# The experts' side work on TensorE: other chunks for the scattered blocks, gathered pieces and transposed selections

**Trace summary.** One profiled execution on the slowest core, in us unless ns is written; L12 is line 12 of the kernel. 1 busy time (PEld: TensorE's weight loads), 2 busy tenths in 40 slices (PEclk: granted clock), 3 DMA queues, 4 the chain that ended last, 5 costly groups with the idle time before them and its releaser, 6 DMA issues.

```text
span 1305.7 us, 16253 instructions
## 1 busy us (share of the span) xinstructions
PE 1251.8 (96%) x6018; PEld 985.1 (75%) x6018; DVE 1134.4 (87%) x1039; ACT 967.7 (74%) x998; POOL 66.6 (5%) x49
## 2 busy tenths in 40 slices
PE   9998999999988999999999999999999999999995
PEld 7987888888976786777777777777777777777763
DVE  6776654557788999999999999999999999999997
ACT  5766433345767787888888888888888888888884
POOL 2000510005100110000000000000000000000000
PEclk8998999998998999999999999999999999999998
DMA  9733565553342999999999999999999999999992
GB/s 349 292 130 126 190 212 191 192 192 132 129 161 97 344 349 383 378 394 426 399 414 421 407 395 382 421 405 417 418 409 385 398 405 421 420 408 404 427 411 88
DMA packets 59765, 421.78 MB, mean 323 GB/s; under 512 B 6896, under 2 KB 7056, under 8 KB 9504
## 3 DMA queue, kind: packets, MB, share of 16 engines
q1 hardware_dynamic: 57440, 413.16, 79.7%
q0 software_dynamic: 1856, 7.37, 1.6%
q10 hardware_dynamic: 384, 0.13, 0.0%
HBM read 418.02 MB, written 2.62 MB: 322 GB/s over the span
## 4 chain that ended last, share of the span: by engine, by line
PE 67%; DVE 18%; ACT 7%; DMA 5%; issue 3%; POOL 0%; SPq 0%; DVEq 0%; POOLq 0%; ACTq 0%
PE ps L1648 14%; PE ps L1650 14%; PE ps L1649 14%; DVE rest L1025 12%; PE ps L1887 5%; PE ps L1885 5%; ACT head L625 4%; DMA stage<-units 4%; PE ps L1935 2%; PE ps L1933 2%; PE ps L1903 2%; DMA xa<-x 2%; PE ps L1895 1%; PE ps L2024 1%; PE ps L1741 1%
## 5 line engine op out<-in xcount | busy, mean ns | idle before, releaser
L1025 DVE TENSOR_TENSOR rest<-stage,head 128x2048 fp32r<-128x2048 f32 x391 | 897.9, 2321 | 27.9 <-ACT head L625 27.7
L625 ACT ACTIVATE head<-stage 128x2048 fp32r<-128x2048 f32 x391 | 740.7, 1912 | 37.6 <-PE ps L1650 18.5
L1648 PE MATMUL ps<-head,hT_head 128*128 128x512 f32 x312 | 122.6, 393 | 0.0
L1650 PE MATMUL ps<-head,hT_rest 128*128 128x512 f32 x312 | 122.2, 392 | 0.0
L1649 PE MATMUL ps<-rest,hT_head 128*128 128x512 f32 x312 | 121.9, 391 | 0.0
L1648 PE MATMUL ps<-head,xT_head 128*128 128x512 f32 x240 | 96.2, 401 | 1.6 <-DVE xT_rest L1212 1.0
L693 ACT ACTIVATE hT_head<-ps 128x256 fp32r<-128x256 f32 (+1 forms) x67 | 27.9, 417 | 92.6 <-PE ps L1903 91.9
L1650 PE MATMUL ps<-head,xT_rest 128*128 128x512 f32 x240 | 94.5, 394 | 0.0
L1649 PE MATMUL ps<-rest,xT_head 128*128 128x512 f32 x240 | 94.5, 394 | 0.0
L1885 PE MATMUL ps<-head,xg_even 128*128 128x512 f32 x224 | 91.2, 407 | 0.0
L1648 PE MATMUL ps<-head,xg_even 128*128 128x512 f32 x224 | 90.4, 404 | 0.0
(11 more groups left out here) (286 smaller groups left out, 2040.1 us busy)
## 6 DMA issues: line engine op xcount, KB each, us to landing
stage<-units SPq DMA_DIRECT2D x391, 1024.0 KB, 7.2
ln_rows<-ln_g POOLq DMA_DIRECT2D x4, 512.0 KB, 6.7
ln_rows<-ln_b POOLq DMA_DIRECT2D x4, 512.0 KB, 9.9
rel_bias_by_distance<-rb_rows POOLq DMA_DIRECT2D x1, 1536.0 KB, 10.8
xT_in<-x_channels SPq DMA_DIRECT2D x2, 512.0 KB, 6.8
xa<-x SPq DMA_DIRECT2D x1, 1024.0 KB, 20.9
bias<-rel_bias_by_distance POOLq DMA_DIRECT2D x1, 1024.0 KB, 11.6
out<-xa SPq DMA_DIRECT2D x4, 256.0 KB, 2.0
```

Of the source, the lines that this page charges most:

```text
L625: act.activation(head_of(k), stage[:, k % STAGE_SLOTS, :], ACT.Copy).then_inc(head_ready, 1)
L1025: dve.tensor_tensor(rest[:, k % STAGE_SLOTS, :], stage[:, k % STAGE_SLOTS, :], head_of(k).bitcast(F32), ALU.subtract).then_inc(rest_ready, 1)
L1648: pe.matmul(dst, lhs_head, rhs_head, start=start, stop=False, skip_group_check=True)
L1650: return pe.matmul(dst, lhs_rest, rhs_head, start=False, stop=stop, skip_group_check=True)
```

**Old kernel.**

- median of 3 runs: 1307.71 us
- lowest and highest: 1303.23 and 1308.04 us
- the profiled execution, its own time: 1307.51 us
- its span: 1305.7 us
- PE busy: 1251.8 us (96%)
- DVE busy: 1134.4 us (87%)
- ACT busy: 967.7 us (74%)
- PE's share of the chain that ended last: 67%
- HBM read: 418.02 MB, 322 GB/s over the span

**Computes.**

```python
def moe_swiglu(x, router_w, w_gate, w_up, w_down):
    ...
    logits = (xf @ router_w).astype(jnp.float32)
    top_vals, top_idx = lax.top_k(logits, TOP_K)
    top_w = jax.nn.softmax(top_vals, axis=-1)
    comb = jnp.sum(jax.nn.one_hot(top_idx, N_EXPERTS, dtype=jnp.float32) * top_w[..., None], axis=1)
    out = jnp.zeros((b * s, d), jnp.float32)
    for e in range(N_EXPERTS):
        ye = swiglu(xf, w_gate[e], w_up[e], w_down[e]).astype(jnp.float32)
        out = out + comb[:, e:e + 1] * ye
```

**Patch.** The side work is put into other iterations, and into every second one where the experts alternate: iterations in which the down is a heavy chunk's and the next gate and up a light one's. A block took four iterations in a row, now every second of eight. The eight pieces of a set took four iterations in a row (two in each); now they take six iterations over a stretch of eleven, with one or two in each (the set of experts 2 and 3: four iterations in a stretch of six). The transposes of the selections come earlier, which needs four buffers `selT` in place of two. TensorE's waits for the PSUM banks 6 and 7 are derived from the table: each use waits for the one before it in the same bank. `block_bank` swaps the two banks of the blocks. The number of matmuls and their sizes stay.

```diff
-TURN_SEL = {9: 0, 10: 1}
+SELECT = {2: 1, 10: 2}
+GATHER = {3: [(1, 0), (1, 1), (1, 2)], 4: [(1, 3), (1, 4), (1, 5)], 5: [(1, 6), (1, 7)]}
+GATHER.update({13: [(2, 0), (2, 1)], 15: [(2, 2), (2, 3)], 17: [(2, 4), (2, 5)], 18: [(2, 6), (2, 7)]})
+TURN_SEL, WEIGH = {6: 0, 8: 1}, {9: 0}
 for _n in range(1, PAIRS):
-    TURN_SEL[START[2 * _n + 1] - 4] = 2 * _n
-    TURN_SEL[START[2 * _n + 1] + 4] = 2 * _n + 1
-WEIGH = {11: 0}
-for _n in range(1, PAIRS):
-    WEIGH[START[2 * _n + 1] + 5] = _n
-SELECT = {2: 1}
-GATHER = {3: [(1, 0), (1, 1), (1, 2)], 4: [(1, 3), (1, 4), (1, 5)], 5: [(1, 6), (1, 7)]}
-for _at, _n in WEIGH.items():
+    _at = START[2 * _n]
+    TURN_SEL.update({_at - 2: 2 * _n, _at: 2 * _n + 1})
+    WEIGH[_at + 7] = _n
     if _n + 2 < len(SETS):
-        SELECT[_at + 1] = _n + 2
-        for _k in range(0, KD, 2):
-            GATHER[_at + 2 + _k // 2] = [(_n + 2, _k), (_n + 2, _k + 1)]
+        SELECT[_at + 8] = _n + 2
+        _at = END[2 * _n - 1] + 1
+        GATHER.update({_at: [(_n + 2, 0), (_n + 2, 1)], _at + 10: [(_n + 2, 6), (_n + 2, 7)]})
+        GATHER.update({_at + 2 * _k - 2: [(_n + 2, _k)] for _k in range(2, 6)})
...
-SCATTER = {END[_e] + 2 + _b: (_e, _b) for _e in range(EXPERTS - 2) for _b in range(BLOCKS)}
+SCATTER = {END[_e] + 2 + _e % 2 + 2 * _b: (_e, _b) for _e in range(EXPERTS - 2) for _b in range(BLOCKS)}
...
-        selT = sb("selT", [P, 2, SEQ], F32R)
+        selT = sb("selT", [P, 4, SEQ], F32R)
...
+        def block_bank(b):
+
+            return 7 - b % 2
+
+        last_use, prior = {}, {}
+        for c in range(MOE_CHUNKS):
+            uses = [(block_bank(SCATTER[c][1]), "block", SCATTER[c])] if c in SCATTER else []
+            uses += [(6, "turn", (TURN_SEL[c],))] if c in TURN_SEL else []
+            uses += [(7, "weigh", (WEIGH[c],))] if c in WEIGH else []
+            uses += [(piece_bank(*piece), "piece", piece) for piece in GATHER.get(c, ())]
+            for bank, kind, which in uses:
+                prior[kind, which] = last_use.get(bank)
+                last_use[bank] = kind, which
...
             def scatter(again, e, b):
 
                 i, h = divmod(b, 2)
-                n = again * ADDS + BLOCKS * e + b
                 pe.wait_ge(selT_ready, again * EXPERTS + e + 1)
-                pieces_done(again, 2 + e // 2)
-                if n > 1:
-                    pe.wait_ge(added, n - 1)
+                bank_free(again, "block", e, b)
```

More of the change, by code:

```diff
@@ L893, in take_selT @@
                 act.wait_ge(selT_ps, again * EXPERTS + e + 1)
-                act.activation(selT[:, e % 2, :], ps[:, 6, 0:SEQ], ACT.Copy).then_inc(selT_ready, 1)
+                act.activation(selT[:, e % 4, :], ps[:, 6, 0:SEQ], ACT.Copy).then_inc(selT_ready, 1)
             def experts(again):
@@ L1515, in add_tokens @@
                 dve.wait_ge(scattered, again * ADDS + BLOCKS * e + b + 1)
-                dve.tensor_tensor(xa[:, i, cols], ps[:, 6 + b % 2, :], xa[:, i, cols], ALU.add).then_inc(added, 1)
+                dve.tensor_tensor(xa[:, i, cols], ps[:, block_bank(b), :], xa[:, i, cols], ALU.add).then_inc(added, 1)
             def take_back():
@@ L2033, in pieces_done, with bank_free @@
                     pe.wait_ge(xg_gained_act, gained_act_of(again, s, k))
+            def bank_free(again, kind, *which):
+                earlier = prior[kind, which]
+                if earlier is None:
+                    if again:
+                        pieces_done(again, 0)
+                    return
+                kind, which = earlier
+                if kind == "block":
+                    e, b = which
+                    pe.wait_ge(added, again * ADDS + BLOCKS * e + b + 1)
+                elif kind == "turn":
+                    pe.wait_ge(selT_ready, again * EXPERTS + which[0] + 1)
+                elif kind == "weigh":
+                    pe.wait_ge(slot_w_ready, again * PAIRS + which[0] + 1)
+                else:
+                    pieces_done(again, *which)
             def gather_later(again, s, k):
                 pe.wait_ge(sel_ready, again * len(SETS) + s + 1)
[L2038 to L2044, removed]
+                bank_free(again, "piece", s, k)
                 if again or s > 1:
@@ L2052, in scatter @@
                 i, h = divmod(b, 2)
-                n = again * ADDS + BLOCKS * e + b
                 pe.wait_ge(selT_ready, again * EXPERTS + e + 1)
-                pieces_done(again, 2 + e // 2)
-                if n > 1:
-                    pe.wait_ge(added, n - 1)
+                bank_free(again, "block", e, b)
                 tok, cols = slice(i * P, (i + 1) * P), slice(h * 512, (h + 1) * 512)
                 pe.wait_ge(ye_ready, 2 * (again * EXPERTS + e) + h + 1)
-                pe.matmul(ps[:, 6 + b % 2, :], selT[:, e % 2, tok], ye_head[:, cols], start=True, stop=False)
-                pe.matmul(ps[:, 6 + b % 2, :], selT[:, e % 2, tok], ye_rest[:, cols], start=False, stop=True
+                pe.matmul(ps[:, block_bank(b), :], selT[:, e % 4, tok], ye_head[:, cols], start=True, stop=False)
+                pe.matmul(ps[:, block_bank(b), :], selT[:, e % 4, tok], ye_rest[:, cols], start=False, stop=True
                           ).then_inc(scattered, 1)
@@ L2073, in close @@
                 pe.matmul(dst, ident[:, :], xa[:, i, cols], start=True, stop=False, skip_group_check=True)
-                pe.matmul(dst, selT[:, e % 2, tok], ye_head[:, cols], start=False, stop=False, skip_group_check=True)
-                pe.matmul(dst, selT[:, e % 2, tok], ye_rest[:, cols], start=False, stop=False, skip_group_check=True)
+                pe.matmul(dst, selT[:, e % 4, tok], ye_head[:, cols], start=False, stop=False, skip_group_check=True)
+                pe.matmul(dst, selT[:, e % 4, tok], ye_rest[:, cols], start=False, stop=False, skip_group_check=True)
             def scatter_last(again):
@@ L2086, in scatter_last @@
                         dst = ps[:, 2 + 4 * i + h, :]
-                        pe.matmul(dst, selT[:, e % 2, tok], ye_head[:, cols], start=False, stop=False,
+                        pe.matmul(dst, selT[:, e % 4, tok], ye_head[:, cols], start=False, stop=False,
                                   skip_group_check=True)
-                        pe.matmul(dst, selT[:, e % 2, tok], ye_rest[:, cols], start=False, stop=True,
+                        pe.matmul(dst, selT[:, e % 4, tok], ye_rest[:, cols], start=False, stop=True,
                                   skip_group_check=True).then_inc(summed, 1)
@@ L2094, in turn_sel @@
                 pe.wait_ge(sel_ready, again * len(SETS) + e // 2 + (2 if e else 1))
[L2095 to L2099, removed]
+                bank_free(again, "turn", e)
                 for i in range(TT):
@@ L2104, in slot_weights @@
             def slot_weights(again, n):
-                pieces_done(again, n + 1)
-                if again or n:
-                    pe.wait_ge(added, again * ADDS + 2 * n * BLOCKS)
+                bank_free(again, "weigh", n)
                 for a in range(2):
```

**After the run.** About level: a run takes 0.48% less time than it did.

| | before | after |
|---|---|---|
| median of 17 runs each | 1305.44 us | 1299.17 us |
| lowest and highest | 1300.01 and 1308.41 us | 1294.96 and 1302.31 us |
| span of the profiled execution | 1305.7 us | 1297.3 us |
| PE busy | 1251.8 us | 1246.3 us |
| DVE busy | 1134.4 us | 1134.1 us |

The ratio of after to before is 0.9952, with a 95% interval of 0.9941 to 0.9963: the kernel is 6.3 us faster.

What follows compares the result with a forecast made beforehand. From 540 to 1280 us PE, DVE and DMA were taken to bound the kernel nearly equally. From 1307.7 us, 4 us of fold waits and 1 us from spreading the pieces gave 1303 us, range 1296 to 1309 us.

Steps and rivals of the forecast that it cites:

- The change can only return TensorE's idle time, at most 16.2 us.: From 540 to 1280 us: no operation is removed, so at most PE's idle 740.0 - 723.8 = 16.2 us can return.
- A third of the fold's 12.0 us of waits, 4 us.: TensorE's 15 waits for ScalarE's lower-half copy: work ahead of the fold hides a third of 12.0 us, 4 us.
- Twelve blocks (the scattering of an expert's result) leave the iterations with a heavy gate and up, and fill pauses.: Twelve of 24 blocks, 0.45 us each, move between a light gate and up and the heavy down, hiding fold waits.
- Spreading the pieces adds 1 us in all.: Stretch with pieces in a row: spreading them fills part of its 1.8 us of TensorE idle time; 1 us added in all.
- The evictions leave the path to the fold.: Pieces' evictions and blocks' additions go to the iteration after, away from ScalarE's and VectorE's path to a fold; no separate size.
- The transposes' waits stay.: The transposes' waits for the hidden values, 5.2 us in one of their rows, were expected to stay.
- A faster TensorE meets VectorE and the weights.: Limit on the gain: DVE is nearly as full, and ScalarE already waits 9.4 us for the weights.
- The rival: Additions and evictions delay heavy hidden values 0.5 us in some 20 iterations: 1314 us; chance 0.09 for slower by over 0.5%.

**Why the prediction was right, and where a step of it missed.**

The prediction was 1303 us against 1307.7, or 5 us faster. Measured were 1299.17 against 1305.44 us, ratio 0.9952 (0.9941 to 0.9963), or 6.3 us faster. The direction and the size held. That the size did is in part luck: the blocks brought nothing, and two moves that the prediction left out, those of the slot weights and of VectorE's selection, come to some 3 us by their lengths.

The main cause: side work on TensorE went from places where it added its length to places where TensorE was pausing anyway, nearly all of it in iterations 35 to 48 and 63 to 76 (an iteration is one step of the loop over the 112 weight chunks). These lasted 111.07 and 111.11 us before, 108.27 and 108.10 after: 5.8 us of the 7.5 us by which the profiled executions differ in the experts. TensorE was without a matmul for 2.35 us of the first of them before (111.07 - 108.72), and for 0.64 us after. Four things add up there, 2.9 us by their lengths in the first stretch, where 2.80 were measured:
- The slot weights' matmuls (the weight of each gathered token), 0.88 us, left the stretch for iteration 28 or 56. The stretches that took them in kept their length in these two profiles (106.57 and 106.20 us for iterations 21 to 34, 106.20 and 106.21 for 49 to 62), but equal work in 21 to 34 took from 105.87 to 108.59 us in three profiles, so that they were free there is not shown by this.
- Two pieces (parts of the gathering of the next experts' tokens), 0.93 us, stand ahead of the fold in iteration 35, where TensorE had paused for 1.05 us because ScalarE also evicts an expert's result (the fold is the extra matmul that a light chunk needs once ScalarE has copied the lower half of its result). The fold begins 6.34 us into the iteration with the pieces and without them.
- VectorE's selection for the next experts left iteration 42. It had delayed the hidden values and with them TensorE's transposes: iteration 42 took 8.19 us in the kernel before and 7.54 in the one after, 0.65 us less. It stands in iteration 29 now.
- The transposes of a selection left iteration 40 for 47, where the fold had a pause of 0.64 us ahead of it, of which 0.17 is left: 0.47 us.

What the runs showed of this: with the tables of before in the changed code the kernel took 1305.81 us (ratio 1.0008), so buffers, banks and waits alone bring nothing that can be measured, and the two stretches lasted 111.19 and 111.12 us again. With the pieces one iteration later they lasted 109.84 and 109.92 us and the pause in 35 was back. With the pieces in a row, two to an iteration, two of them took 0.92 us and one spread piece 0.48, so a piece has one price and the gain is the filled pause. Six copies of the slot weights' matmuls that nothing reads, 5.3 us of work, raised the time by 1.4 us in the stretches that took the real ones in, and by 3.0 us in those that gave them up, where 1.68 of 1.76 us were paid in iterations 35 to 48. The intervals of these two times overlap. No run moved the slot weights or the selection alone; the copies only bear on the first, and iteration 42 on the second.

Point by point:
- *The change can only return TensorE's idle time, at most 16.2 us.* Held: the time without a matmul in those 740 us went from 16.2 to 10.3 us.
- *A third of the fold's 12.0 us of waits, 4 us.* Too small: they fell to 6.7 us, by 5.3. The pauses in iterations 35, 47, 63 and 75 went from 3.4 us to 0.2. Most of the others stand in iterations that differ from profile to profile.
- *Twelve blocks (the scattering of an expert's result) leave the iterations with a heavy gate and up, and fill pauses.* This step failed. With all 24 blocks put beside the heavy gate and up the pauses ahead of the fold were 9.0 us in place of 9.2, and the pair of iterations 22 and 23 took 15.00 in place of 15.04 us. A block costs its 0.46 us in either place. The pieces, the slot weights, the transposes and VectorE's selection did the work.
- *Spreading the pieces adds 1 us in all.* The size is near, the reason another: a piece costs the same in a row, but two of them fill a pause in iteration 35 and two in 63, 0.93 us each time, or 1.9 us. The prediction left out that the slot weights and the selection move as well, by their lengths 0.88 and 0.65 us in each of the two stretches.
- *The evictions leave the path to the fold.* Not shown. ScalarE's copy of the lower half still sets the fold of iteration 35, at 6.34 us.
- *The transposes' waits stay.* Held within 0.5 us: 5.2 before, 4.8 after in the row that was named.
- *A faster TensorE meets VectorE and the weights.* ScalarE's wait for the weights stayed at 9.4 us.
- The rival, additions and evictions delaying the heavy hidden values by 0.5 us each, did not come: iterations 22 and 24, which come right after a block now, took 7.55 and 7.54 us, as long as iteration 32 (7.55), which has no side work near it. Its 1314 us doesn't follow from its terms either: 20 delays of 0.5 us are 10 us, which gives 1317.7 us with the gain lost.

The Trainium skill, "Perfetto Trace Analysis", section "Optimization Strategy", says that where the most contended engine changes over time, a kernel may gain by interleaving those regimes. By that rule this kernel should gain from moving TensorE's side work out of the stretches where it adds its length, and the trace agrees: 5.8 us there, while iterations 21 to 34, 49 to 62 and 77 to 90, which took work in, kept their length within 0.4 us. The same page, section "Identifying the Most-Contended Engine", judges TensorE's room by its share of the peak rate (MFU) and by the busy share of its weight loads. For the second of these the measurement decides otherwise. In iterations 35 to 48 that share is 82.67 of 108.27 us, 76%, and a copy of the slot weights' matmuls, 0.88 us, put there still cost its full length on the spot.

**What to carry to other kernels.**

When three engines are nearly full, cut the trace by the kernel's own periods rather than by even slices, and take the length of each period: the one that gets longer with the side work is the one to relieve. Whether the others take it for nothing has to be measured; here 5.3 us of idle copies cost 1.4 us there. Look for pauses that other work causes at a fixed place (here an eviction ahead of a fold), and put just so much independent work ahead of them. Write down everything that moves with the work, on every engine: here a selection by VectorE, which the prediction didn't count, moved as well. For the blocks it made no difference which half of a balanced pair they stood in, so measure the pair, not the iteration. And find a period that no edit has touched: how much it varies between profiles (105.87 to 108.59 us here) says which differences can be read at all.

**What the runs showed of the hardware.**

TensorE dropped to half its clock for some 3 us in five of the eight profiles and not in the other three, at the same place. In the trace of the kernel after, a pause of 1.9 us stands ahead of iteration 9, and then (windows, columns as above):

```profile
495.80:497.70 1.90, 0.00 (x1) 0.01 (x1) 1.90 (x3) 0.15 (x1) 0.00 (x0) 1.00 1.02 429
498.00:501.30 3.30, 3.30 (x10) 2.19 (x9) 3.30 (x3) 2.46 (x3) 0.00 (x0) 0.50 1.03 408
501.40:505.00 3.60, 3.60 (x21) 2.92 (x20) 3.11 (x2) 2.51 (x2) 0.00 (x0) 1.00 1.01 428
```

The granted clock is 0.50, the level of 1.2 GHz, and matmuls start every 0.43 us in place of 0.23. That made the iteration 9.38 us long, where the kernel with the blocks in even iterations took 7.80 us with the same pause of 1.92 us in the same place and no drop. It is worth 1.6 us of a single profile, which is a quarter of the effect studied here. The profile of the kernel before has the drop too (a clock of 0.50 from 499.1 to 502.2 us), so it is not a part of the 7.5 us between the two. But the three profiles without it are shorter by these 1.6 us, so profiles should be compared stretch by stretch, not by their spans.
